# NSA heads split inside the output part ahead, attention steps at 3/2 instead of 4/3

**Profiler page.** One profiled execution on the slowest core, in us unless ns is written; L12 is line 12 of the kernel. 1 busy time (PEld: TensorE's weight loads), 2 busy tenths in 40 slices (PEclk: granted clock), 3 DMA queues, 4 the chain that ended last, 5 costly groups with the idle time before them and its releaser, 6 DMA issues.

```text
span 3386.6 us, 40637 instructions
## 1 busy us (share of the span) xinstructions
PE 3322.5 (98%) x16752; PEld 2802.6 (83%) x16752; DVE 1984.5 (59%) x2605; ACT 1569.6 (46%) x2164; POOL 59.8 (2%) x62
## 2 busy tenths in 40 slices
PE   9999999999999999999999999999999999999998
PEld 8888888888888888778888888788877788888887
DVE  5875665565766757564444455564766644444555
ACT  4573454454544544454444444453454544444443
POOL 0000000000001010000000000000000000000000
PEclk9999999999999999999999999999999999999999
DMA  6455445455543434355555554554322555555544
GB/s 253 162 198 197 162 159 192 163 189 186 187 164 118 156 113 162 149 186 187 186 199 186 199 186 175 186 220 174 133 104 100 186 186 187 199 186 199 187 175 160
DMA packets 83352, 592.50 MB, mean 175 GB/s; under 512 B 9248, under 2 KB 9760, under 8 KB 12512
## 3 DMA queue, kind: packets, MB, share of 16 engines
q1 hardware_dynamic: 80880, 576.24, 46.4%
q0 software_dynamic: 2288, 13.67, 1.1%
HBM read 587.77 MB, written 2.10 MB: 174 GB/s over the span
## 4 chain that ended last, share of the span: by engine, by line
PE 93%; DVE 4%; ACT 2%; issue 1%; DMA 0%; POOL 0%; POOLq 0%; SPq 0%; ACTq 0%; DVEq 0%
PE ps L2620 91%; DVE wlo L1439 1%; ACT whi L627 1%; PE ps L3432 1%; DVE l L2255 0%; PE ps L2770 0%; ACT sq L637 0%; PE ps L3407 0%; DVE xres L1721 0%; DVE l L1802 0%; DVE l L1801 0%; DVE xx L1575 0%; DVE l L1818 0%; PE ps L2860 0%; DMA raw<-in_ev_in 0%
## 5 line engine op out<-in xcount | busy, mean ns | idle before, releaser
L1439 DVE TENSOR_TENSOR wlo<-raw,whi 128x1024 fp32r<-128x1024 f32 x1091 | 1309.9, 1220 | 896.7 <-ACT whi L627 895.3
L2620 PE MATMUL ps<-whi,xx 128*128 128x512 f32 x5184 | 1653.9, 394 | 18.7 <-DVE xx L1687 8.2
L627 ACT ACTIVATE whi<-raw 128x1024 fp32r<-128x1024 f32 x1091 | 1131.7, 1055 | 912.0 <-PE ps L2620 812.9
L2620 PEld LDWEIGHTS ps<-whi,xx 128*128 128x128 f32 x5184 | 974.0, 188 | 225.2 <-issue 14.3
L2620 PE MATMUL ps<-wlo,xx 128*128 128x512 f32 x2592 | 1010.0, 390 | 0.0
L2620 PE MATMUL ps<-xx,whi 128*128 128x512 f32 (+3 forms) x2464 | 783.0, 375 | 3.0 <-DVE xx L1462 2.9
L2620 PE MATMUL ps<-xx,wlo 128*128 128x256 f32 x2160 | 606.9, 281 | 0.0
L2620 PEld LDWEIGHTS ps<-wlo,xx 128*128 128x128 f32 x2592 | 487.7, 188 | 95.2
L2620 PEld LDWEIGHTS ps<-xx,whi 128*128 128x128 f32 (+2 forms) x2464 | 440.3, 186 | 88.4 <-DVE wlo L1439 3.7
L2620 PEld LDWEIGHTS ps<-xx,wlo 128*128 128x128 f32 x2160 | 405.8, 188 | 3.2 <-issue 1.9
L2620 PE MATMUL ps<-whi,fhh 128*128 128x512 f32 x704 | 274.7, 390 | 0.0
(11 more groups left out here) (355 smaller groups left out, 1683.8 us busy)
## 6 DMA issues: line engine op xcount, KB each, us to landing
raw<-in_ffn_gu SPq DMA_DIRECT2D x176, 1024.0 KB, 4.8
raw<-in_ffn_down SPq DMA_DIRECT2D x88, 1024.0 KB, 4.8
raw<-in_ab_in SPq DMA_DIRECT2D x64, 1024.0 KB, 4.8
raw<-in_ev_in SPq DMA_DIRECT2D x63, 1024.0 KB, 4.8
raw<-in_od_in SPq DMA_DIRECT2D x48, 1024.0 KB, 4.8
raw<-in_nsa_in SPq DMA_DIRECT2D x40, 1024.0 KB, 4.8
raw<-in_ev_out SPq DMA_DIRECT2D x16, 1024.0 KB, 4.7
raw<-in_od_out SPq DMA_DIRECT2D x16, 1024.0 KB, 4.8
```

Source lines behind the costliest of these rows:

```text
L627: self.e.activation(m.hi[i % NSPLIT][:, 0:w], m.raw[t % NRAW][:, off:off + w], ACT.Copy).then_inc(*self.up("hi", i))
L1439: self.e.tensor_tensor(m.lo[i % NSPLIT][:, 0:w], m.raw[t % NRAW][:, off:off + w], m.hi[i % NSPLIT][:, 0:w].bitcast(F32), SUB).then_inc(*se ...
L2620: return self.e.matmul(out, l, r, start=start, stop=stop, skip_group_check=True)
```

**Timings so far.**

- median of 3 runs: 3388.44 us (3387.76 to 3391.77)
- profiled execution, its time: 3388.39 us
- its span: 3386.6 us
- TensorE matmul busy (PE): 3322.5 us, 98%
- TensorE weight loads (PEld): 2802.6 us, 83%
- VectorE busy (DVE): 1984.5 us, 59%
- ScalarE busy (ACT): 1569.6 us, 46%
- granted clock, mean: 0.998
- chain of work that ended last: PE 93%, DVE 4%, ACT 2%, issue 1%

**Task.**

```python
def _nsa_mixer(u, w_in, cmp_pos, cmp_w1, cmp_w2, w_out):
    z = (u @ w_in).astype(jnp.float32)
    q, kc, vc, ks, vs, kw, vw, gl = jnp.split(z, cuts, axis=-1)
...
    s_c = jnp.einsum('bghtd,bjgd->bghtj', qg, k_cmp) - slopes[:, :, None, None] * dist_c
    p_c = masked_softmax(s_c, dist_c >= 0)
    o_cmp = jnp.einsum('bghtj,bjge->bghte', p_c, v_cmp)
...
    o_slc = lax.map(sel_block, (q_b, idx_b, t_b))        # every block is selected at 256 tokens
...
    o_win = jnp.einsum('bghnqk,bgnke->bghnqe', p_w, vb).reshape(b_, G, HP, t_, C_DV)
...                                                      # gated sum of the three, then @ w_out
```

**Modification.** The rate under the output projection becomes 3/2. On ScalarE and VectorE the splits of heads 4n to 4n+3 are emitted after the first piece by which their eight head-halves have been emitted as done, within the query projection for n = 0 and within output part n - 1 otherwise. `heads(n)` issues them only if that has not happened. ScalarE waits for the piece of the last query block that read the same rows of the left operand, in place of waiting for the whole block. TensorE's own stream differs by the rate alone.

```diff
@@ -20,7 +20,7 @@
 NSPLIT = 5
 
 R1 = ((1, 2), (1, 1), (1, 1))
-R4 = ((7, 5), (4, 3))
+R4 = ((7, 5), (3, 2))
 R3 = ((5, 3), (7, 4), (1, 1), (6, 5))
 TILE = 2048
 HALF = 1024
@@ -374,6 +374,7 @@
         self.beat = 0
         self.f = set()
         self.last = None
+        self.between = None
 
     def wait_ge(self, *event):
 
@@ -462,6 +463,22 @@
             self.tick()
             self.used += 1
             self.tick()
+            if self.between:
+                self.between()
+
+    def heads_between(self):
+
+
+        n = self.placed
+        if n < 4 and ("o", 8 * n + 7) in self.f and self.used >= self.l4_last + n + 2:
+            self.place_heads(n)
+
+    def heads(self, n):
+
+        if self.placed == n:
+            while ("o", 8 * n + 7) not in self.f:
+                self.step()
+            self.place_heads(n)
 
     def proj_small(self):
         self.ahead()
@@ -1291,6 +1308,8 @@
             *self.up("l4_gl", frees=[b]))
         self.sq_turned = ("l4_glT",)
         self.bg(self.attention4(), R4[0])
+        self.l4_last = self.used + 28
+        self.placed, self.between = 0, self.heads_between
         for i in range(4):
             self.proj(4)
             self.f.add(("q", i))
@@ -1298,17 +1317,17 @@
         for n in range(4):
             self.heads(n)
             if n == 3:
+                self.between = None
                 self.finish()
             self.out_part("nsa_out", n, [n], dst=m.l4_m, last=n == 3, first=n == 0, norm="m4", held=n == 3)
         self.boundary("nsa_out", 3, (2, 3), m.l4_m, "m4", "x5", "norm12")
         self.bg(self.entry_post("x5", "l4", "norm12"))
         self.ends("l4")
 
-    def heads(self, n):
-        while ("o", 8 * n + 7) not in self.f:
-            self.step()
+    def place_heads(self, n):
+        self.placed += 1
         for k in range(4 * n, 4 * n + 4, 2):
-            self.to_lhs("l4", self.m.l4_q[:, k:k + 2, :], k, 2, ("acc", "l4_q", 3), ("l4_o", 2 * (k + 1) + 1))
+            self.to_lhs("l4", self.m.l4_q[:, k:k + 2, :], k, 2, ("used", self.l4_last + n), ("l4_o", 2 * (k + 1) + 1))
 
     def compress(self):
         m, e = self.m, self.e
@@ -2452,22 +2471,27 @@
         self.evict_small(m.sq[0:48, 0:256], "l4_small", 48)
         self.finish()
         self.bg(self.attention4(), R4[0])
+        self.l4_last = self.used + 28
+        self.placed, self.between = 0, self.heads_between
         for i in range(4):
             self.pair_block([m.l4_q[:, i * 4 + 2 * q:i * 4 + 2 * q + 2, :] for q in range(2)], "l4_q", i, SQ)
             self.f.add(("q", i))
         self.rate = R4[1]
         for n in range(4):
-            while ("o", 8 * n + 7) not in self.f:
-                self.step()
-            for k in range(4 * n, 4 * n + 4, 2):
-                self.to_lhs("l4", m.l4_q[:, k:k + 2, :], k, 2)
+            self.heads(n)
             if n == 3:
+                self.between = None
                 self.finish()
             self.out_part("nsa_out", n, [n], dst=m.l4_m, last=n == 3, first=n == 0, norm="m4", gpost=m.l4_gpost,
                           loaded="l_gbc4", held=n == 3)
         self.boundary("nsa_out", 3, (2, 3), m.l4_m, "m4", m.l4_gpost, "l_gbc4", "l4", "x5", "norm12")
         self.bg(self.entry_post("x5", "l4", "norm12"))
         self.ends("l4")
+
+    def place_heads(self, n):
+        self.placed += 1
+        for k in range(4 * n, 4 * n + 4, 2):
+            self.to_lhs("l4", self.m.l4_q[:, k:k + 2, :], k, 2)
 
     def compress(self):
         m, e = self.m, self.e
```

**Estimate beforehand.** The prediction took TensorE to bound the kernel and summed 8.2 + 0.9 + 3.5 - 2.5 to about 10 us saved. It forecast 3378.5 us, between 3375 and 3383.5, with 0.83 on faster by over 0.2%.

**Outcome.** Faster: a run takes 0.51% less time than it did.

The changed kernel takes 3372.37 us (3371.58 to 3372.99), the kernel before 3390.11 us beside it: a ratio of 0.9949 with a 95% interval of 0.9937 to 0.9962, or 17.7 us less. The profiled execution took 3371.58 us with a span of 3369.8 us, 16.8 us under the span before.

A forecast was written before the change was run, and what follows sets the result against it.

The forecast's parts named there:

- TensorE is the bound and the holes lie at the part boundaries: Whole kernel: TensorE bounds it, also under the NSA projections; its holes come at the output projection's four parts, 8.2 us.
- These waits should nearly go: Output projection's four parts: TensorE's four waits for head splits, 8.2 us, longest 2.8, nearly vanish with splits issued earlier.
- The second gain: Ahead of output part four: attention's last steps no longer run back to back, since 3/2 ends them inside part three; 3.5 us.
- The sum: Output projection's gains and deduction added: 8.2 + 0.9 + 3.5 - 2.5, about 10 us.
- The clock: At the first part's wait: 3.20 us of TensorE work at clock 0.72 returns to full clock, saving an estimated 0.9 us.
- The deduction: Output projection: 2.5 us taken off for last splits with barely two pieces of cover and less VectorE time before transposes.
- The way to slower: Remaining 19 head-halves: transposes mostly wait 0.64 us for VectorE, 12 us against 8.2 gained, ending near 3392 us; slower 0.04.

**Why the prediction was wrong.**

The kernel fell by 17.7 us, the forecast was 10, and 3372.37 us lies 2.6 us under its range. The main cause of the gain is the pace, and in the output projection not how many steps are made but where they fall. With 3/2 in place of 4/3 alone the kernel took 3377.39 us, 12.0 us less; some 3.6 us of that lie behind the layer. With the earlier splits alone it took 3387.02 us, 2.3 us less, and the interval includes no change. A block of the output projection has two weight pieces and four ticks, and at 3/2 one of the four makes no step. With both changes and this empty tick moved from first to last the kernel took 3383.28 us, so that 10.9 of the 17.7 us were lost again.

- **TensorE is the bound and the holes lie at the part boundaries: right, but not all of them.** TensorE's idle time in the output projection went from 12.95 to 4.06 us. Waits of 8.2 us lay at the boundaries; another 3.84 us lay inside the parts.
- **"These waits should nearly go" (8.2 us): right for three of four.** The waits of 1.60, 2.07 and 1.70 us are gone. The first, 2.80 us, became one of 3.41 us for probabilities, because VectorE still evicted the last query block ahead of the softmax. With that eviction put later the wait vanished and the kernel took 3369.37 us. The net is 4.8 us, not 8.2.
- **The second gain (3.5 us), put into the last steps ahead of part four, which 3/2 ends inside part three: this step failed.** The steps did end there, but the rows were misread. Of the 4.2 us of waits for probabilities, 1.79 us lie in the query projection and stay (in the changed kernel at 2396.09 us). Of the 3.97 us idle in the stretch ahead of part four, 2.07 us are the wait for the heads of part three, which the 8.2 us already hold. The closing run held only 0.83 us. The other 3.84 us (1.47 with 0.24 behind it, 1.07 and 1.06) came in the middle of the parts, where a step emitted on a block's first tick stood behind the eviction of the block before it. The rate 4/3 has a period of three ticks and drifts over the four ticks of a block; 3/2 repeats with the block. With the counter as it happened to stand, the tick left out is the one right behind the eviction (ScalarE's in part one, VectorE's from part two on). All these waits went, 4.67 us in place of 3.5: the size was near by luck, by another path.
- **The sum ended with the output projection: here the larger miss.** The pace counter outlives the layer. At 4/3 it left 4 on ScalarE and VectorE, worth two steps ahead of time in the next stage, and TensorE waited 1.3 and 1.8 us for weights; at 3/2 it left 0. With the counter set to 0 in the kernel before, these waits vanished, the stretch behind the layer became 3.6 us shorter, as under the change, and the kernel took 3384.65 us against 3389.35.
- **The clock (0.9 us): it did not come.** The hole stayed, so the low clock stayed: 0.69 over the 5.15 us behind it before, 0.67 over 5.10 us after. Where the hole was closed the clock read 1.00.
- **The deduction (2.5 us): about the right size, in the wrong place.** It was put on the last splits and on closer steps; the last part did not wait for its heads, and the loss was the 3.41 us at the first.
- **The way to slower, transposes waiting at the closer pace: such waits exist, but closeness did not bring them.** With the step rate unchanged and only the empty tick last, 3.5 us of such waits came back, beside 2.7 us for moved probabilities. What decides is the place of the steps.

The third point rests on these lines of the kernel before: the wait in the query projection, two evictions by VectorE with TensorE's wait half a block behind each, and the wait of the closing run.

```profile
2398.00 0.63 PE L3407 MATMUL ps<-cst,l4s 128*128 128x128 f32 x4 [1.79 <-DVE l4s L2538]
...
2542.06 1.29 DVE L1695 TENSOR_TENSOR l4big<-ps,l4big 128x512 f32<-128x512 f32 x2 [2.15 <-PE ps L2620]
...
2547.35 0.41 PE L3407 MATMUL ps<-cst,l4s 128*128 128x128 f32 x2 [1.07 <-DVE l4s L2538]
...
2600.00 1.29 DVE L1695 TENSOR_TENSOR l4big<-ps,l4big 128x512 f32<-128x512 f32 x2 [2.34 <-PE ps L2620]
...
2605.30 0.41 PE L3407 MATMUL ps<-cst,l4s 128*128 128x128 f32 x2 [1.06 <-DVE l4s L2538]
...
2610.95 0.71 PE L2620 MATMUL ps<-l4pt,l4vs 128*128 128x128 f32 x4 [0.83 <-ACT l4pt L1353]
```

The splits are worth more beside the pace (3377.39 to 3372.37 us) than alone. At 4/3 the last heads are not done when part four begins, so its wait of 1.70 us stays, and TensorE that no longer waits for heads waits for probabilities instead (from 2.4 to 6.9 us in the output projection).

VectorE and ScalarE issue what the program emitted in that order, whatever is ready: moving one eviction behind one piece removed a wait of 3.41 us. The Trainium skill (PSUM — Partial Sum Buffer, "Engine vs sequencer instructions") says that the queues of ScalarE, VectorE and GpSimdE are strict FIFO; the trace agrees, with that 3.41 us.

What stays open: another rate whose steps also avoid the evictions was not tried. With the empty tick third the kernel took 3376.61 us, 6.7 us less than with it last, though a step falls on the first tick in both; why is not shown. The traces account for 15.0 us (11.4 and 3.6) of the 16.8 between the two profiled executions. Of these, 2.5 us are TensorE's busy time in the output projection (135.05 to 132.54 us), with a low-clock stretch of about equal cost in both (some 1.6 and 1.7 us); no run shows what they are made of.

**What to carry to other kernels.**

Where background steps are paced into a stream of blocks, choose the rate so that its period is the block's, and put the empty slot right behind the other engines' eviction. The period alone is not enough: the same rate with the slot at the block's end gave back 10.9 of 17.7 us. A pace counter that runs on over stage boundaries is hidden state: set it where a stage begins, or a change in one stage will move the order in the next. When a wait is taken off an engine, ask what the engine behind that wait was doing meanwhile, since that is the next wait.

**What was not expected of the hardware.**

The same hole can cost different amounts of clock. Behind a wait of 2.80 us for the heads the kernel before ran 5.15 us at a mean granted clock of 0.69 (a loss of some 1.6 us of work, 5.15 x 0.31); the kernel with the pace alone, behind an equal wait of 2.80 us, ran longer at the lower level (window: stretch, length, PE, PEld, DVE, ACT, POOL busy, granted clock, DMA share, GB/s):

```profile
2490.20:2500.00 9.80, 9.79 (x29) 7.92 (x30) 5.82 (x20) 2.54 (x10) 0.00 (x0) 0.51 0.30 108
```

Here 9.80 us at 0.51, nearly all at 1.2 GHz, lose some 4.8 us (9.80 x 0.49). A third kernel with the same wait, the kernel before with the pace counter set to 0 behind the layer, ran 5.00 us at 0.66. The profiled execution with the 9.80 us, at 3379.98 us, was the slowest of its kernel (3376.31 to 3379.98). In the low stretch of the kernel before, 512-column matmuls start 0.43 us apart (2490.41 and 2490.84), at full clock in the changed kernel 0.23 us (2485.05 and 2485.28). The Trainium skill (TensorE: Matmul & The Clock Gate, "Wait — 56ns, not 53.3ns?") gives 426.7 ns and 215.7 ns for back-to-back matmuls of 512 columns at the two levels; the trace agrees on the first and is a little above on the second.
